# First weight units in two parts, y and the softmax ahead of the last scan, five more raw places

### Which function is being tuned?

```python
h = rms_norm(x, norm_pre_mix)                       # x: 1 x 1024 x 1024, float32
u, y, q, k, v, g_lru_pre, g_attn_pre = split(h @ w_in)   # 1280, 1280, 1024, 256, 256, 1024, 1024
# recurrent branch
u = causal_depthwise_conv(u, conv_w) + conv_b       # width 4
r = sigmoid(blocks(u) @ w_rg + b_rg); i = sigmoid(blocks(u) @ w_ig + b_ig)
log_a = -8.0 * r * softplus(-lru_lambda)
a = exp(log_a); b = sqrt(-expm1(2 * log_a)) * (i * u)
lru = scan(h_t = a_t * h_(t-1) + b_t) * gelu(y)
# attention branch: 16 heads, 4 kv heads, chunks of 64, window of 2 chunks, alibi, a sink per head
attn = softmax([q @ k.T / 8 + alibi, sink])[..., :-1] @ v
merged = sigmoid(g_lru_pre + b_l) * (lru @ w_lru_br) + sigmoid(g_attn_pre + b_a) * (attn @ w_attn_br)
x = x + rms_norm(merged @ w_out, norm_post_mix)
h = rms_norm(x, norm_pre_ffn)
x = x + rms_norm((silu(h @ w_gate) * (h @ w_up)) @ w_down, norm_post_ffn)   # D_FF = 2816
```

### What does the change do?

The first two units are loaded in two parts: columns 0 to 255 ahead of x tiles 0 and 1, the rest ahead of tile 2; the casts follow the same order. The products of u 0 and u 1 take the low half of x last, and the row statistics follow them instead of coming ahead of tile 7. Five units of the branch gates (ga0 0 and 1, gl1 1 to 3) get raw places of their own, in space of x that is free after the last u unit. Behind the last u unit, the first 1,024 columns of y are gated by GeLU in ScalarE's last steps, and they are turned and multiplied into the first eight tiles of the scan, then split, before the last tile's scan; both pairs' softmax comes before that scan too. On SyncE the attn0 units 0 to 2 and the lru units 8 and 9 come ahead of lru 6.

```diff
-LO_AT[0] = [U["v", 1] + 1] + 3 * [U["u", 2] + 1]
-LO_AT[1] = [U["q0", 0] + 1] + 2 * [U["q0", 1] + 1] + [U["gate", 0] + 1]
+LO_AT[0] = 4 * [U["q0", 0] + 1]
+LO_AT[1] = 2 * [U["q0", 0] + 1] + 2 * [U["gate", 0] + 1]
...
+N_ONCE = len(ONCE)
+ONCE.update({U["ga0", i]: i for i in range(2)})
+ONCE.update({U["gl1", 1 + i]: ONCE_T + 3 + i for i in range(3)})
...
+QUEUE = list(range(2, N_UNITS))
+for _unit in [("attn0", 0), ("attn0", 1), ("attn0", 2), ("lru", 8), ("lru", 9)]:
+    QUEUE.remove(U[_unit])
+    QUEUE.insert(QUEUE.index(U["lru", 6]), U[_unit])
...
+FIRST = 2 * P
...
-        lru_lo = at("lru_lo", [P, KR, OWN], F32R, reg_mix + 4 * D_RNN)
+        lru_lo = [at("lru_lo0", [P, 8, OWN], F32R, reg_rstd), at("lru_lo1", [P, KR - 8, OWN], F32R, reg_mix + 4 * D_RNN)]
...
@@ SyncE @@
+                    if ONCE.get(n, 0) >= ONCE_T:
+                        sync.wait_ge(pt_done, 3 * PAIRS)
...
-                    sync.wait_ge(*((unit_done, done("u", KR - 1)) if ONCE[n] < 2 else
+                    sync.wait_ge(*((unit_done, done("u", KR - 1)) if ONCE[n] < 2 or UNITS[n][0] == "gl1" else
...
+            def first_part(s):
+                sync.dma_start(raw_of(s)[:, 0:FIRST], w_d[W_ROW[s]][:, 0:FIRST]).then_inc(part_loaded[s], 16)
+            def rest(s):
+                sync.dma_start(raw_of(s)[:, FIRST:UC], w_d[W_ROW[s]][:, FIRST:UC]).then_inc(w_loaded[RAW_SLOT[s]], 16)
...
                 if k < 2:
-                    weights(k)
+                    first_part(k)
+                if k == 2:
+                    rest(0)
+                    rest(1)
                 sync.dma_start(x_raw[:, k % XS, :], x_d[k]).then_inc(x_loaded[k], 16)
-            for n in range(2, N_UNITS):
+            for n in QUEUE:
                 weights(n)
@@ TensorE @@
+            def first_proj():
+                for k in range(KD):
+                    c = slice(k * P, (k + 1) * P)
+                    pe.wait_ge(x_hi_made, k + 1)
+                    for i in range(3):
+                        if i == 2:
+                            pe.wait_ge(x_lo_made, k + 1)
+                        for s in range(2):
+                            n = U["u", s]
+                            if i == 0 and k == 0:
+                                pe.wait_ge(part_lo_made, s + 1)
+                            if i == 0 and k * P == FIRST:
+                                split_ready(n)
+                            w, x = ((hi_of(n), x_hi), (lo_of(n), x_hi), (hi_of(n), x_lo))[i]
+                            for b in range(HB):
+                                last = mm(ps[:, 2 * s + b, :], w[:, c], x[:, k, b * 512:(b + 1) * 512], ...
...
-            in_proj((0, 1))
+            first_proj()
+            statistics()
+            key_unit(0)
             rstd_rows()
-            for i in range(2):
-                key_unit(i)
+            key_unit(1)
...
-            for i in range(3):
+            for i in range(4):
                 own_unit("gl1", i)
             gates(KR - 2)
-            own_unit("gl1", 3)
             turn_queries()
             pe.wait_ge(act_out, 4)
-            for i in range(2):
+            for i in range(3):
                 own_unit("ga0", i)
             gates(KR - 1)
-            for i in range(2, 4):
-                own_unit("ga0", i)
+            own_unit("ga0", 3)
+            pe.wait_ge(dve_out, 2)
+            own_unit("y2", 0)
             scores(0)
-            pe.wait_ge(dve_out, 2)
-            for i in range(2):
-                own_unit("y2", i)
+            own_unit("y2", 1)
             pe.wait_ge(dve_out, 3)
-            for i in range(2):
-                own_unit("gl0", i)
+            own_unit("gl0", 0)
+            turn_y(0, 8, 0)
             scores(1)
-            for i in range(2, 4):
+            for i in range(1, 4):
                 own_unit("gl0", i)
             pe.wait_ge(act_out, 5)
-            for i in range(2):
-                own_unit("ga1", i)
+            own_unit("ga1", 0)
             turn_probs(0)
-            for i in range(2, 4):
+            for i in range(1, 4):
                 own_unit("ga1", i)
-            turn_y(0, 8)
             turn_probs(1)
-            weigh_values(0)
-            turn_y(8, 2)
             for k in range(KR):
                 if k % 8 == 0:
                     pe.wait_ge(lru_lo_made, k // 8 + 1)
...
                 if k == 2:
+                    turn_y(8, 2, 2)
+                    weigh_values(0)
+                if k == 5:
                     pe.wait_ge(lru_made, 2)
                     weigh_values(1)
@@ ScalarE @@
             for k in range(KD):
-                hi_upto(min(k + 1, 2))
+                if k < 2:
+                    part_hi(k)
+                if k == 2:
+                    rest_hi(0)
+                    rest_hi(1)
                 x_in(k)
...
             rate(KR - 2)
+            gelu(slice(0, D), 4)
...
             exps(0)
             exps(1)
+            branch_gate(1)
+            lru_split(0, slice(0, 8))
+            own_out("y2", y_f[:, D:D_RNN])
+            hi_upto(U["lru", 0] + 1)
+            exps(2)
+            exps(3)
...
+            probs_hi(0)
+            hi_upto(U["lru", 2] + 1)
             gate_root(KR - 1)
-            own_out("y2", y_f[:, 1024:D_RNN])
-            act.wait_ge(act_out, 5)
-            fn(y_f[:], y_f[:], ACT.Gelu_apprx_tanh).then_inc(y_gelu, 1)
+            gelu(slice(D, D_RNN), 5)
...
@@ VectorE @@
-            lo_upto(U["y2", 1] + 1)
             gate_out(1)
-            gated_input(KR - 1)
             softmax_in(0)
             softmax_in(1)
+            gated_input(KR - 1)
+            lru_out(0, slice(0, 8), 8)
             softmax_out(0)
+            softmax_in(2)
             softmax_out(1)
-            softmax_in(2)
             softmax_in(3)
             gate_out(2)
-            amplitude(KR - 1)
             softmax_out(2)
-            recur(KR - 1)
+            lru_split(0, slice(0, 8))
             lo_upto(U["lru", 0] + 1)
             softmax_out(3)
             lo_upto(U["lru", 1] + 1)
             probs_lo(0)
-            lru_out(0, slice(0, 8), 8)
+            lo_upto(U["lru", 2] + 1)
+            amplitude(KR - 1)
             gate_out(3)
-            lru_split(0, slice(0, 8))
-            lo_upto(U["lru", 2] + 1)
+            recur(KR - 1)
+            probs_lo(1)
...
```

More of the change, by code:

```diff
@@ L89 @@
 TURN = [unit for unit in UNITS if unit not in (("gate", KR - 2), ("gate", KR - 1))]
-TURN.insert(TURN.index(("gl1", 2)) + 1, ("gate", KR - 2))
-TURN.insert(TURN.index(("ga0", 1)) + 1, ("gate", KR - 1))
+TURN.insert(TURN.index(("gl1", 3)) + 1, ("gate", KR - 2))
+TURN.insert(TURN.index(("ga0", 2)) + 1, ("gate", KR - 1))
 DONE = [TURN.index(unit) + 1 for unit in UNITS]
@@ L159 @@
 F_AT = RAW + B_RAW
-X_AT = F_AT + F_RAW + len(ONCE)
+X_AT = F_AT + F_RAW + N_ONCE
 FRONT_RAWS = [None if n in ONCE else ring(RING[n], RAW, RING[N_B_RAW], B_RING, N_UNITS, []) for n in range(N_FFN)]
@@ L338, in build @@
         half_near, inverted = sem("half_near"), sem("inverted")
+        part_loaded = [sem(f"part_loaded{s}") for s in range(2)]
+        part_hi_made, part_lo_made = sem("part_hi_made"), sem("part_lo_made")
         alibi_made = sem("alibi_made")
@@ L466, in _ @@
             pool.dma_start(x_f[:, 4, 0:2 * KEYS], alibi_d[:, 0, 0:2 * KEYS]).then_inc(alibi_loaded, 16)
+            mix(KR - 1)
             pool.dma_start(x_f[:, 0:4, 0:H], rows_d[:, 0:2 * D].rearrange("o (b c) -> o b c", b=4)
                            .broadcast_to([P, 4, H])).then_inc(gate_b_loaded, 16)
-            mix(KR - 1)
             pool.wait_ge(alibi_loaded, 16)
@@ L484, in _ @@
                                         .broadcast_to([P, GRP, KEYS]), ALU.mult).then_inc(probed, 1)
+            pool.wait_ge(unit_done, done("lru", 7))
+            pool.dma_start(x_own[:], x_own_d).then_inc(x_own_loaded, 16)
             pool.wait_ge(pv_done, KV)
@@ L505, in statistics @@
                 last.then_inc(stat_mm, 1)
-            def in_proj(tiles):
+            def first_proj():
                 for k in range(KD):
[L510 to L518, removed]
-                            pe.wait_ge(x_lo_made, k + 1)
-                        c = slice(k * P, (k + 1) * P)
-                        for i, (w, x) in enumerate(((hi_of(n), x_hi), (hi_of(n), x_lo), (lo_of(n), x_hi))):
+                    c = slice(k * P, (k + 1) * P)
+                    pe.wait_ge(x_hi_made, k + 1)
+                    for i in range(3):
+                        if i == 2:
+                            pe.wait_ge(x_lo_made, k + 1)
+                        for s in range(2):
[5 more added lines that the diff above has]
+                            w, x = ((hi_of(n), x_hi), (lo_of(n), x_hi), (hi_of(n), x_lo))[i]
@@ L522, in in_proj @@
                             for b in range(HB):
-                                last = mm(ps[:, bank + b, :], w[:, c], x[:, k, b * 512:(b + 1) * 512],
```

(148 more changed lines are left out.)

4 lines of the change are left out of this document (removed).

### Where does the old version spend its time?

How to read it: one execution, slowest core, us unless ns; L and a number is a source line. 1 busy time by engine, 2 the same in 40 slices (tenths; PEclk the granted TensorE clock), 3 DMA queues, 4 the chain that set the end, 5 groups by cost and what they waited for, 6 DMA issues and landing times.

```text
span 416.1 us, 4923 instructions; the slowest of 8 cores (409.8 to 416.1 us)
## 1 busy us (share of the span) xinstructions
PE 391.3 (94%) x1788; PEld 304.3 (73%) x1788; DVE 345.7 (83%) x384; ACT 298.0 (72%) x378; POOL 31.7 (8%) x46
## 2 busy tenths in 40 slices
PE   6799999999999999999799995999979999999993
PEld 6687987878878887878465643778758888888772
DVE  1797998897888889798966879799989999988883
ACT  2995457866868775959378597684789778777763
POOL 1000010011100010004640023000000000000000
PEclk9699999999999999999999998899998999999998
DMA  7984236225524052316759994999999999999951
GB/s 183 285 250 135 56 108 176 98 79 137 134 82 151 28 162 101 127 28 168 203 172 295 309 305 137 278 304 306 306 333 343 341 296 327 341 339 313 302 211 51
DMA packets 28920, 86.37 MB, mean 208 GB/s; under 512 B 3168, under 2 KB 8288, under 8 KB 28768
## 3 DMA queue, kind: packets, MB, share of 16 engines
q1 hardware_dynamic: 27280, 80.81, 61.8%
q0 software_dynamic: 1616, 5.24, 4.9%
HBM read 83.16 MB, written 0.52 MB: 201 GB/s over the span
## 4 chain that ended last, share of the span: by engine, by line
PE 39%; DVE 23%; ACT 18%; DMA 12%; issue 6%; POOL 1%; SPq 0%; DVEq 0%; ACTq 0%
PE ps L523 11%; PE ps L578 8%; PE ps L579 7%; PE ps L580 7%; DVE uc L1216 6%; DVE g_i L1242 5%; DMA xl_f<-w_units 5%; DMA f_raw<-w_units 5%; ACT L951 3%; ACT g_e L936 3%; DVE g_i L1231 2%; DVE uc L1234 2%; ACT g_r L946 2%; ACT g_i L951 2%; ACT w_hi L887 2%
## 5 line engine op out<-in xcount | busy, mean ns | idle before, releaser
L1148 DVE TENSOR_TENSOR w_lo<-w_raw,w_hi 128x1024 fp32r<-128x1024 f32 (+1 forms) x49 | 54.5, 1117 | 15.7 <-ACT w_hi L887 15.5
L887 ACT ACTIVATE w_hi<-w_raw 128x1024 fp32r<-128x1024 f32 (+1 forms) x49 | 46.2, 962 | 13.6 <-PE ps L523 6.1
L523 PE MATMUL ps<-x_hi,w_hi 128*128 128x512 f32 x160 | 51.2, 402 | 4.8 <-DVE x_lo L1158 4.8
L523 PE MATMUL ps<-x_lo,w_hi 128*128 128x512 f32 x160 | 50.7, 399 | 0.0
L523 PE MATMUL ps<-x_hi,w_lo 128*128 128x512 f32 x160 | 50.4, 397 | 0.0
L1216 DVE SCALAR_TENSOR_TENSOR uc<-u_raw,par,uc 128x1024 f32<-128x1024 f32 x30 | 38.8, 1293 | 3.1 <-ACT uc L911 2.4
L523 PEld LDWEIGHTS ps<-x_hi,w_hi 128*128 128x128 f32 x160 | 30.3, 192 | 12.0 <-issue 5.0
L523 PEld LDWEIGHTS ps<-x_lo,w_hi 128*128 128x128 f32 x160 | 30.7, 192 | 7.0
L523 PEld LDWEIGHTS ps<-x_hi,w_lo 128*128 128x128 f32 x160 | 30.7, 192 | 6.9
L911 ACT ACTIVATE uc<-u_raw,par 128x1024 f32<-128x1024 f32 x10 | 12.5, 1247 | 22.4 <-DVE u_raw L1209 22.4
L590 PE MATMUL ps<-w_raw,x_tok 128*128 128x512 f32 (+1 forms) x52 | 22.5, 568 | 3.6 <-DMA w_raw<-w_units 2.8
(11 more groups left out here) (260 smaller groups left out, 966.3 us busy)
## 6 DMA issues: line engine op xcount, KB each, us to landing
w_raw<-w_units SPq DMA_DIRECT2D x54, 512.0 KB, 5.6
f_raw<-w_units SPq DMA_DIRECT2D x31, 512.0 KB, 19.1
xl_f<-w_units SPq DMA_DIRECT2D x23, 512.0 KB, 19.2
x_f<-w_units SPq DMA_DIRECT2D x21, 512.0 KB, 18.9
b_raw<-w_units SPq DMA_DIRECT2D x10, 512.0 KB, 10.3
x_raw<-x_t SPq DMA_DIRECT2D x8, 512.0 KB, 9.5
w_raw<-w_gates SPq DMA_DIRECT2D x10, 256.0 KB, 2.7
mix_hl<-uc_hl POOLq DMA_DIRECT2D x12, 128.0 KB, 3.7
```

Source lines behind the costliest of these rows:

```text
L523: last = mm(ps[:, bank + b, :], w[:, c], x[:, k, b * 512:(b + 1) * 512], start=(k == 0 and i == 0), stop=(k == KD - 1 and i == 2))
L887: fn(shaped(hi_of(n)[:, c], n), raw_of(n), ACT.Copy).then_inc(w_hi_made, 1)
L1148: tt(shaped(lo_of(n)[:, c], n), raw_of(n), shaped(rd(hi_of(n)[:, c]), n), ALU.subtract).then_inc(w_lo_made, 1)
```

### How long did it take before?

| what | before |
|---|---|
| time, median of 2 runs | 418.51 us (417.88 to 419.15) |
| profiled execution, its own time | 418.03 us |
| span of its slowest core | 416.1 us (8 cores: 409.8 to 416.1) |
| PE busy | 391.3 us (94%) |
| DVE busy | 345.7 us (83%) |
| ACT busy | 298.0 us (72%) |
| moved by DMA | 86.37 MB, mean 208 GB/s |

### Faster or slower?

New time over old: 0.9944, so faster.

The changed kernel took 416.0 us where the kernel before took 418.28 us on the same chip; the ratio is 0.9944, with a 95% interval from 0.9926 to 0.9961. On another chip, beside the last experiment, the ratio was 0.9921 (0.9891 to 0.9951). The gain is real, about 2.3 to 3.3 us, and a third or less of the 10.4 us that were forecast; 416.0 us lies above the range.

The account below looks back on a forecast made before the run. It took the front to wait for bytes, later units for TensorE, the end for saturated transfers; 4.8 + 7.1 - 1.5 = 10.4 us of gain gave 408.0 us, 8 times in 10 between 402.5 and 415.5 us.

Parts of the forecast that it names:

- 4.8 us at the front: First units and x tiles: products start 3.6 us earlier and 1.2 us of lost clock returns, 4.8 us together.
- 5.6 us in the middle: From the branch gates to the last scan: 7.1 us of TensorE waits removed, less 1.5 us of new waits.
- the end to follow: From 370 to 400 us the DMA share is 1.00, so weights, too, must start earlier.
- products can start 3.6 us earlier: At the front: tile 0 about 2.15 us earlier, low half of x used last, first product near 9.4 us, not 12.96.
- half of the lost clock, 1.2 us, returns: TensorE from 13 to 39.5 us: about 2.4 us lost to the lower clock level; starting closer behind warm-up returns 1.2 us.
- The later units carry this on.: Units after the front are bound by TensorE and carry its 4.8 us on.
- 7.1 us of waits less 1.5 us of new ones: Middle: waits of 2.8 us for a first-ring transfer and 4.3 us for normalised probabilities mostly go; busy VectorE adds 1.5 us.
- room of 6.7 us in the transfers before: DMA share 0.82 from 228 to 265 us leaves 6.7 us; with the front's 4.8 us, 11.5 us for earlier weights.
- The way named for no gain: Last scan and successors, behind more VectorE work, hold up last lru units and transfers into freed places: about 420 us.

Follow-up runs that it names:

- the last experiment: The changed kernel with 31 instead of 24 warm-up products: ratio 0.9927 (0.9905 to 0.9950) to the kernel before.
- the front's part of the change alone: Kernel before plus units 0 and 1 in two parts, new order of first products, casts and statistics, and split order of the first two steps: ratio 1.0010.
- the middle's part of the change alone: Kernel before plus y, softmax and first lru units ahead of the last scan, five raw places and new load order: ratio 0.9937.

### Why was the prediction wrong?

The forecast gain of 10.4 us was made of 4.8 us at the front and 5.6 us in the middle, with the end to follow. The main cause of the miss: the front's 4.8 us came to nothing in time. With the front's part of the change alone the kernel took 1.0010 of the time of the kernel before (0.9987 to 1.0032). TensorE starts earlier, but then meets waits that the sum put at nothing, and on the late cores, one of which sets the time, the clock falls as it did before. The gain of the middle came, but the feed-forward network gave 2 to 3 us of it back, because its weights arrive at 326 to 331 GB/s on all eight cores whenever it starts.

- **The front, "products can start 3.6 us earlier, and half of the lost clock, 1.2 us, returns".** This is the step that failed. The earlier start nearly came: 3.0 us in the mean of the eight cores (12.3 to 9.3 us), though tile 0 was cast 1.7 us earlier and not 2.15. What follows it was left out of the sum. On every core TensorE then waits 0.8 to 1.3 us for the low half of the second unit's first part, where only one core of the kernel before had any idle time (0.4 us) between its first product and 24 us; and ahead of the first gates, at 62 to 67 us, it waits 0.9 to 2.6 us where it had been 0 to 0.8. That these waits are what ate the gain is read from the traces; no run took them away.
- **The same step, the clock.** In the mean the granted clock from 12 to 16 us rose from 0.61 to 0.83, but it came back on five cores alone, to 1.00. On three late ones TensorE was idle for 2.1 to 3.1 of the 4 us before that, and the clock was 0.50 or 0.57, where the kernel before had 0.50 to 0.66 on seven cores. The Trainium skill ("TensorE: Matmul & The Clock Gate", Part 1) states that the array's clock has two levels, 1.2 and 2.4 GHz, set by how busy the engine has lately been; the 0.50 behind more idle time and the 1.00 behind less agree with it. From the slowest core before to the slowest core after, the start is 2.6 us earlier, the second unit's low half costs 1.2 us, the wait at the first gates 0.6 us more, and the clock from 12 to 16 us is 0.50 on both: about 0.8 us should be left, and the tenth u tile came 0.6 us earlier (200.9 to 200.3 us).
- **"The later units carry this on."** In the mean 2.2 us were left at the second u tile (51.9 to 49.7 us) and 1.3 us at the tenth. The latest core's second u tile came 1.0 us earlier (53.2 to 52.2 us), its tenth 0.3 us later (201.5 to 201.8 us). Between the third and the fourth tile two cores took 21.4 and 21.9 us where the others took 19.3 us. Putting the old order of the weight splits back did not cure it (ratio 0.9955), so what sets that wait stays open.
- **What holds the late cores in the front.** With seven more warm-up products every core kept the full clock up to 16 us, and the time was the same (0.9927 beside 0.9921): the first product came 1.0 us later in the mean, and in the profiled execution one core's tile 2, cast at 18.3 us, was last. Splitting the units moves tiles 0 and 1 forward and leaves the same bytes ahead of tile 2. With 512 KB less ahead of it, it was cast 2.3 us earlier, but in the mean the second u tile only 0.3 us. Neither cause was shown to be the only one.
- **The middle, "7.1 us of waits less 1.5 us of new ones".** The total held as far as the network, in part by luck. From the tenth u tile to the network's first product the cores took 104.6 us in the mean instead of 110.3: 5.7 us, where 5.6 were forecast. But TensorE's idle time in that stretch fell only from 10.6 to 7.1 us. On the slowest core the wait for the first-ring transfer went from 2.8 to 0 us and that for the probabilities from 4.3 to 1.1 us, while waits of about 4 us, not 1.5, were new or grew: for weight splits (0.7 to 2.2 us), 1.3 us ahead of one tile's gates and 1.1 us ahead of the first scores. The other 2.2 us of the 5.7 are busy time, and there the granted clock from 228 to 265 us was 0.91 on every core before and 0.95 to 1.00 after, a gain that the prediction did not have. With the middle's part of the change alone the ratio was 0.9937, all of the measured gain.
- **"The end must follow; there is room of 6.7 us in the transfers before."** Room there was, but it was not used: from 228 to 265 us the DMA share of the slowest core was 0.77, where it had been 0.82, as the loads wait there for places that the work itself frees. In these 37 us the load queue of that core waited 11.0 us for products of the branch gates and y and 8.2 us for the last scan; before, 7.8 and 11.7 us. So the weights did not come earlier in step with the work: in the mean the network's first product came 7.0 us earlier, its last weights 4.0 us (400.1 to 396.1 us). With half of the network's bytes left out, the changed kernel had a ratio of 0.9876 instead of 0.9944 and 0.9921, while the kernel before did not change (1.0012); TensorE's idle time from 310 to 390 us fell from 2.4 to 0.1 us on the slowest core. The Trainium skill ("HBM Reference", Specifications) gives about 358 GB/s as a core's share when both cores of a pair read; the measured 326 to 331 GB/s are below that, and the measurement counts.
- **The way named for no gain** was that the last scan and its successors hold up the transfers. The last scan did end later (254.5 to 260.1 us on the latest core), but the network's transfers started earlier all the same (its first weights were issued at 278.4 instead of 282.7 us on the latest core) and the time did not go to 420 us.

### What carries over to other kernels?

Do not count an earlier start as a gain before following the engine to its next waits: here a start that was 3.0 us earlier met a wait of about 1.2 us two products later, for an operand that another engine made in its old order. Look at all cores, as the slowest sets the time: the spread between them (here 7.0 to 9.2 us for the cast of the first tile) decides whether a change at the start is worth anything. Before a gain is counted up to the end, ask whether a later stage runs at the rate of its transfers; if it does, test by halving its bytes, in the kernel before and in the changed one. Count free DMA time ahead of such a stage only if there are free places to load into.

### What did the runs show of the hardware?

On core 3 of the changed kernel TensorE paused twice behind the warm-up, from 8.75 to 9.81 us and for 1.28 us up to 11.81 us, and the granted clock from 12 to 16 us was 0.57; its neighbour, core 2, paused once, for 0.86 us, and kept 1.00. In the profiled executions two neighbouring cores ended 4.2 to 6.7 us apart with the changed kernel, 3.1 to 4.6 us with the kernel before. With all eight cores loading, each moved 326 to 331 GB/s from 310 to 390 us in these two executions, and in no other run with all the network's weights more than 336 GB/s.
